# Ten row-statistics loads moved from SyncE's DMA queue to GpSimd's, in a hybrid attention layer

### What is the reference?

```python
h = rmsnorm(x, g_mix)
z = h @ w_in                      # q, k, v of 8 dilated heads, q, k, v of 8 forgetting heads, 8 gates
ya = dilated_attention(qa, ka, va)             # 8 heads, three (window, dilation) branches, ALiBi
log_f = log_sigmoid(gate + b_forget)
yf = forgetting_attention(qf, kf, vf, log_f)   # 8 heads, causal, + c[t] - c[s], c = cumsum(log_f)
x = x + concat(ya, yf) @ w_out
x = x + cross_attention(rmsnorm(x, g_xattn), rmsnorm(mem, g_mem))   # 4 heads
a = relu(rmsnorm(x, g_mlp) @ w_up)
x = x + (a * a) @ w_down
y = rmsnorm(x, g_final)           # rmsnorm: x * rsqrt(mean(x*x) + 1e-6) * g
```

### Which lines change?

The helper `natural_tile` and its ten calls leave SyncE's program. GpSimd's program issues the same ten loads, into the same two buffers, between its three memsets and its first subtraction. Tile 0 now waits until three half rows have their high part (`hT_hi_done` at 3), tile 1 until five have; tiles 2 to 9 wait for the square two before them, as they did. What is loaded, and what ScalarE and VectorE do and in which order, stays.

```diff
--- before.py
+++ after.py
@@ -538,12 +538,6 @@
                         else:
                             sp.dma_start(raws[0][:, HALF:D], unit_source(0)[:, 1, :]).then_inc(raw_loaded[0], 16)
 
-            def natural_tile(i):
-
-                if i >= 2:
-                    sp.wait_ge(n_sq, i - 1)
-                sp.dma_start(x_nat[i % 2][:], x_t[i] if i < TT else mem_t[i - TT]).then_inc(x_loaded[i % 2], 16)
-
             def gain(dst, g, done):
                 sp.dma_start(dst[:], g.rearrange("(a d) -> a d", a=1).to_broadcast([P, D])).then_inc(done, 16)
 
@@ -551,11 +545,9 @@
             xT_row(1)
             unit(1)
             xT_row(2)
-            natural_tile(0)
             sp.dma_start(ident[:], ident_c).then_inc(ident_loaded, 16)
             xT_row(3)
             unit(2)
-            natural_tile(1)
             xT_row(4)
             sp.dma_start(gate_raw[:], w_in_k[:, :, GATE_COL:GATE_COL + 8]).then_inc(gate_loaded, 16)
             sp.dma_start(b_col[:], b_forget.rearrange("(h a) -> h a", a=1)).then_inc(b_loaded, 16)
@@ -567,12 +559,8 @@
             xT_row(7)
             for n in range(6, 8):
                 unit(n)
-            for i in range(2, TT):
-                natural_tile(i)
             sp.dma_start(bias_k, bias_k_c).then_inc(bias_copied, 16)
             sp.dma_start(bias_q, bias_q_c).then_inc(bias_copied, 16)
-            for i in range(TT, TT + MT):
-                natural_tile(i)
             for n in range(8, U_K):
                 unit(n)
             unit(U_K)
@@ -1290,6 +1278,13 @@
             nc.gpsimd.memset(v_dil[0:HEAD, 0, :], 0.0).then_inc(v_zeroed, 1)
             nc.gpsimd.memset(gate_hl[:].bitcast(f32), 0.0).then_inc(gate_zeroed, 1)
 
+            for i in range(TT + MT):
+                if i < 2:
+                    pool.wait_ge(hT_hi_done, 3 + 2 * i)
+                else:
+                    pool.wait_ge(n_sq, i - 1)
+                nc.gpsimd.dma_start(x_nat[i % 2][:], x_t[i] if i < TT else mem_t[i - TT]).then_inc(x_loaded[i % 2], 16)
+
             def lows(a, b):
 
                 for n in range(a, b):
```

### Where does the old version spend its time?

How to read it: one execution, slowest core, us unless ns; L and a number is a source line. 1 busy time by engine, 2 the same in 40 slices (tenths; PEclk the granted TensorE clock), 3 DMA queues, 4 the chain that set the end, 5 groups by cost and what they waited for, 6 DMA issues and landing times.

```text
span 408.7 us, 5726 instructions; the slowest of 8 cores (407.4 to 408.7 us)
## 1 busy us (share of the span) xinstructions
PE 399.4 (98%) x2080; PEld 342.6 (84%) x2080; DVE 298.1 (73%) x461; ACT 287.4 (70%) x434; POOL 23.7 (6%) x19
## 2 busy tenths in 40 slices
PE   9999999999999999999999999999999999999994
PEld 8888788888878888999999998788887778888883
DVE  3535633357767777989999969884468899988594
ACT  3645768367478676889986664885456999988572
POOL 1000000005400220221000000000000000000000
PEclk9999999999999999999999999999999999999998
DMA  6999747842284202265249999999997999999601
GB/s 151 268 190 255 230 127 225 243 101 65 50 214 92 51 6 54 46 169 152 54 118 265 275 299 279 325 273 278 314 328 232 309 329 316 306 338 322 237 4 51
DMA packets 57946, 81.15 MB, mean 199 GB/s; under 512 B 6272, under 2 KB 31184, under 8 KB 57776
## 3 DMA queue, kind: packets, MB, share of 16 engines
q1 hardware_dynamic: 57792, 80.73, 67.7%
q0 software_dynamic: 128, 0.07, 0.1%
HBM read 80.19 MB, written 0.89 MB: 198 GB/s over the span
## 4 chain that ended last, share of the span: by engine, by line
PE 87%; DVE 5%; ACT 5%; issue 2%; ACTq 0%; POOL 0%; DVEq 0%; POOLq 0%
PE psG L753 16%; PE psO L1012 9%; PE psG L648 5%; PE psG L649 5%; PE psG L650 5%; ACT w_hi L1060 3%; PE psO L788 3%; PE psS L776 3%; PE psG L997 2%; PE psG L998 2%; PE psG L996 2%; PE psO L844 2%; PE psO L846 2%; PE psO L845 2%; DVE w_lo L1323 2%
## 5 line engine op out<-in xcount | busy, mean ns | idle before, releaser
L1323 DVE TENSOR_TENSOR w_lo<-raw,w_hi 128x1024 fp32r<-128x1024 f32 (+1 forms) x119 | 138.6, 1210 | 34.0 <-ACT w_hi L1060 33.8
L1060 ACT ACTIVATE w_hi<-raw 128x1024 fp32r<-128x1024 f32 (+1 forms) x126 | 126.9, 1048 | 27.5 <-DMA raw<-in_w_in 18.7
L753 PE MATMUL psG<-hT_hi,w_hi 128*128 128x512 f32 (+1 forms) x128 | 46.7, 365 | 0.0
L753 PE MATMUL psG<-hT_hi,w_lo 128*128 128x512 f32 (+1 forms) x128 | 45.7, 357 | 0.0
L753 PE MATMUL psG<-hT_lo,w_hi 128*128 128x512 f32 (+1 forms) x128 | 45.6, 356 | 0.0
L1299 POOL TENSOR_TENSOR w_lo<-raw,w_hi 128x1024 fp32r<-128x1024 f32 x8 | 20.1, 2518 | 163.0 <-ACT w_hi L1060 163.0
L1165 ACT ACTIVATE k_hh<-k_scaled 64x512 fp32r<-64x512 f32 (+1 forms) x32 | 18.1, 565 | 14.9 <-DVE k_scaled L1445 14.7
L753 PEld LDWEIGHTS psG<-hT_hi,w_lo 128*128 128x128 f32 x128 | 24.0, 188 | 2.6
L753 PEld LDWEIGHTS psG<-hT_lo,w_hi 128*128 128x128 f32 x128 | 24.1, 188 | 2.2
L753 PEld LDWEIGHTS psG<-hT_hi,w_hi 128*128 128x128 f32 x128 | 24.1, 188 | 2.2
L996 PE MATMUL psG<-w_hi,aT_hi 128*128 128x512 f32 x64 | 25.3, 396 | 0.3 <-ACT a_sq L1260 0.3
(11 more groups left out here) (247 smaller groups left out, 909.4 us busy)
## 6 DMA issues: line engine op xcount, KB each, us to landing
raw<-in_w_up SPq DMA_DIRECT2D x32, 512.0 KB, 16.0
raw<-in_w_down SPq DMA_DIRECT2D x32, 512.0 KB, 16.3
raw<-in_w_in SPq DMA_DIRECT2D x23, 512.0 KB, 6.4
xT<-in_xT SPq DMA_DIRECT2D x16, 256.0 KB, 8.2
x_nat<-in_x SPq DMA_DIRECT2D x8, 512.0 KB, 6.6
raw<-in_w_out SPq DMA_DIRECT2D x8, 512.0 KB, 12.6
raw<-in_w_xv SPq DMA_DIRECT2D x8, 512.0 KB, 13.1
raw<-in_w_xq SPq DMA_DIRECT2D x8, 512.0 KB, 16.8
```

What stands on the lines that cost most here:

```text
L753: mm = nc.tensor.matmul(dst, w[:, tile(k)], h[:, k, tok], start=(r == 0), stop=(r == 3 * KT - 1))
L1060: nc.scalar.activation(dst, src, ACT.Copy, scale=scale).then_inc(done, 1)
L1323: nc.vector.tensor_tensor(dst, src, hi.bitcast(f32), ALU.subtract).then_inc(done, 1)
```

### What were the times without the change?

| | |
|---|---|
| median of 3 runs | 411.8 us (410.63 to 411.81) |
| the profiled execution | 410.68 us, span 408.7 us on its slowest core |
| spans of the 8 cores | 407.4 to 408.7 us, clock 0.995 to 0.999 |
| PE, PEld busy | 399.4 us (98%), 342.6 us (84%) |
| DVE, ACT, POOL busy | 298.1 us (73%), 287.4 us (70%), 23.7 us (6%) |
| chain that ended last | PE 87%, DVE 5%, ACT 5%, issue 2% |
| DMA | 81.15 MB, mean 199 GB/s; the hardware queue q1 67.7% of 16 engines' span, the software queue q0 0.1% |
| x_nat loads | 10 of 512 KB, on q1, 3.2 to 10.5 us from issue to landing |

### What happened to the run time?

New time over old: 1.0045, so close to no change.

The changed kernel took 413.81 us (median of 18 runs, lowest 411.7), the kernel before 411.2 us (lowest 410.63) beside it. The ratio is 1.0045, 95% interval 1.0033 to 1.0056, so on 411.2 us the change costs 1.9 us: 413.1 us. (Both sides had some runs disturbed over whole dies, which lift the median of 413.81; the ratio leaves them out.)

What follows compares the result with a forecast made beforehand. The prediction took TensorE, busy for all of 20 to 40 us, to bound the kernel. It added 1.4 us of new stall, from a possible 2 us, to 411.8 us: 413.2 us, 411.0 to 415.5 in 8 cases of 10.

Steps and rivals of the forecast that it cites:

- No gain from a freed queue: SyncE's queue: nothing taken off it, including 22.85 us held by six natural tiles, lies on the path; gain close to zero.
- a trade of order: First stage: tiles 2 and 3 start near 19 and 26 us, ahead of turned rows 5 and 6, causing a new TensorE stall.
- A delay of about 3 us for rows 5 and 6: DMA engines, 19 to 33 us: 1 MB more makes turned rows 5 and 6 land about 3 us later.
- The stall before row 6 that was forecast: TensorE at row 6: margin 1.0 us, and a 3 us delay brings the total stall to 2 us.
- the 1.5 us forecast before row 5: TensorE at row 5: margin 1.5 us, and a 3 us delay stalls it for 1.5 us.
- The mis-sized term: DMA engines: 1 MB at 253 GB/s is 4.1 us of traffic, of which the free tenth takes about 1 us.
- the free tenth: DMA engines, 90 to 100% busy in 19 to 33 us: the free tenth takes about 1 us of the added traffic.
- The rival: Two queues keep the DMA engines fuller, the margins hold, time stays at 411.6 us; chance of within 0.3% was 0.45.
- room for rows 2 and 3: Tile 0 starts later and leaves room to rows 2 and 3, so part of the delay may be absorbed; 1.4 us taken.

### Why was the prediction right, and which step missed?

The first stage multiplies turned rows (128 features of every token each, split by ScalarE and VectorE) with weights; the natural tiles are loaded only to be squared for the norms. The prediction was that TensorE is never idle in this stage, so that freeing SyncE's queue gains nothing; that natural tiles 2 and 3, on GpSimd's queue, load some 18 us earlier, ahead of turned rows 5 and 6; and that this pushes those rows past their margins and costs 1.4 us, 413.2 us.

**The main cause.** The change takes tiles 2 and 3 (1 MB) out of the order of SyncE's queue and puts them into 20 to 40 us, where the DMA engines were already 90 to 100% busy with the rows and weights that TensorE consumes next. The diff's issues on GpSimd's queue are only the means. Two runs show it. With nothing on GpSimd's queue and just these two tiles issued early by SyncE, the kernel took 1.0045 of the time before (1.0030 to 1.0060), the same as the change (1.0045). With the change kept and just these two tiles given back to SyncE at their old place it took 0.9983 (0.9964 to 1.0003), and TensorE didn't stop between 13 and 110 us. That second run was on a chip with less clock early on, where TensorE needs each row 1 to 2 us later; its rows 4, 5 and 6 were ready on the latest core at 28.9, 34.0 and 39.7 us, and the full clock needs them at 28.99, 34.43 and 39.87. So the first run shows that the two early tiles are enough for the loss; that they are all of it is shown at the lower clock only. GpSimd's queue as such isn't the cause: with all ten tiles on it, but tiles 2 and 3 cut to 32 KB each, the kernel took 0.9987 (0.9962 to 1.0011) on that same chip.

**No gain from a freed queue: right.** TensorE was full from 20 to 40 us and nothing that SyncE issues sooner can shorten that. After the change SyncE reached the later weights at 39.8 us on core 6, where before it reached them at 66.7, and the time got no better.

**The mechanism, a trade of order: right. Its size: too high.** A delay of about 3 us for rows 5 and 6 was forecast from 1 MB at 253 GB/s less the tenth of the engines that was free. With the change they were ready only 1.2 and 2.1 us later than before (medians of the cores): tile 2 was issued at 20 us, but tile 3 only at 26 to 29 us, beside row 5's loads. The stall before row 6 that was forecast stands on cores 3 and 5, 1.7 and 1.8 us; the 1.5 us forecast before row 5 came on no core. The mis-sized term was in part the rate. On core 6, from 10 to 40 us, the tiles moved 2.10 MB in 19.1% of the engines' time, which is 366 GB/s, and SyncE's queue 5.76 MB in 79.7%, 241 GB/s. By the tiles' own rate their 1 MB takes an estimated 2.9 us and not 4.1, so 1.9 us after the free tenth. (With the two tiles early on SyncE's own queue rows 5 and 6 were 3.0 and 4.1 us later. There only tile 2 is issued ahead of row 5, half the bytes of the sum, so these 3.0 us don't confirm it.)

**The other side of the forecast.** The rival was that two queues keep the engines fuller and the margins hold. The engines did move more, 7.87 MB from 10 to 40 us on core 6 against 6.97 before, at about the same busy share; the margins didn't hold.

The Trainium skill, page "DMA: Bandwidth & Descriptors", section "Issuing engines are not separate DMA queues", says that loads run on the same 16 DMA engines and interleave whichever engine started them. The trace agrees: on core 6, from 10 to 40 us, GpSimd's queue took 19.1% of the engines' time and SyncE's 79.7%, full together as SyncE's was alone before (99.2%). After, then before:

```profile
q1 hardware_dynamic: 8816, 5.76, 79.7%
q0 software_dynamic: 576, 2.10, 19.1%
...
q1 hardware_dynamic: 9200, 6.95, 99.2%
```

**The step that missed: tiles 0 and 1.** Their later start was counted as relief (room for rows 2 and 3, and the reason to take 1.4 us in place of 2). There was no relief: rows 2 and 3 were ready at 16.6 and 21.7 us, against 16.2 and 20.2 before (medians). It is the other way round: ScalarE works down one list, and the squares of tiles 0 and 1 stand in it before rows 3 and 4. On the slowest core tile 1 was issued 1.9 us later and landed 12.0 us after its issue instead of 9.2, so its square began 4.7 us later, and the longest stall, 2.1 us, fell before row 4, which the prediction didn't name. Before the change row 4 was ready at 26.4 us (median) and needed at 28.99. The later start of tiles 0 and 1 alone takes 2.0 us of that with tiles 2 and 3 given back, and 2.5 and 2.6 us in two kernels that held tiles 2 and 3 back on GpSimd's queue. Mostly that isn't enough to stop TensorE, but in those two, at the full clock, row 4 was ready on the latest core at 29.8 and 30.0 us, and single cores stopped, for up to 1.23 us before row 4 and in one case 1.73 us before row 3. With tile 2's bytes beside tile 1's, row 4 is ready at 29.1 us, hardly later, but at 31.1 on the latest core. Yet tiles 0 and 1 aren't what the loss rests on: given back to SyncE, with tiles 2 and 3 still early, the kernel took 1.0056 (1.0033 to 1.0079), and TensorE stopped before rows 5 and 6 instead. Which row is late changes from core to core; that the engines are full doesn't. So it is partly luck that the measured 413.1 us agrees with the 413.2 us of the prediction. The kernel before was counted at 411.8 us and came out at 411.2, while the change cost 1.9 us and not 1.4; and the delay was put too high (3 us, against 1.2 and 2.1 us for rows 5 and 6), while a stall that was left out took its place.

**What delaying the tiles does.** Holding tiles 2 and 3 back on GpSimd's own queue didn't cure it. It made 1.0142 (1.0123 to 1.0161) when SyncE was free to issue four later units of weights (2 MB) beside them, with TensorE stopped up to 4.3 us before the half tile, the product behind the last row. With SyncE made to wait as the tiles had made it wait, and the two tiles a little earlier, it was 1.0054, and 1.0067 with tiles 0 and 1 back on SyncE's queue too. Of the places tried with all their bytes, only the old one, behind unit 7 of the weights in SyncE's queue, cost nothing. There the order of the queue lets the urgent loads go first; on another queue a tile shares the engines from the moment of its issue.

**What stays open.** Whether the changed kernel (1.0045) and the one with the first two tiles back (1.0056) differ can't be told within their intervals. The changed kernel wasn't run on the chip with less clock, so the ratio of 0.998 for its cure rests, for the full clock, on the times at which rows were ready. What the later start of tiles 0 and 1 costs by itself at the full clock, between nothing and the 1.7 us that one core showed, was not timed apart from other changes. So part of what the cure gave back may be lost again at the full clock.

### What carries over to other kernels?

- When the DMA engines are full, one queue's order is a schedule. A load moved to another queue doesn't overtake for free: ask which loads it now shares with, and compare each one's margin (ready to used) with the bytes put ahead of it over their own rate in the trace.
- Moving a load also frees the queue it left: look at what that queue issues next, and whether that competes with the moved load.
- An engine that works down a list passes the lateness of an unimportant load (a square for a norm) on to the important item behind it.

### What did the runs show of the hardware that was not expected?

- How long 512 KB take from issue to landing hangs on the other loads in flight: 3.6 to 12.0 us on core 6 after the change, and 14.0 us on one core of the kernel in which SyncE issued 2 MB beside tiles 2 and 3.
- A load on GpSimd's queue isn't slow in itself: its issue kept GpSimd 0.53 to 0.71 us, and with tiles 4 to 9 on it the kernel took the time before (0.9985, 0.9960 to 1.0010).
- How fast the engines move bytes hung on what was loaded: 366 GB/s of the engines' time for the natural tiles (3.6 KB a packet on average) and 241 GB/s for the turned rows and weights beside them (0.65 KB a packet), on core 6 from 10 to 40 us.
- The granted clock of the first 30 us was 0.91 to 0.92 on cores 0 to 3 and 0.95 to 0.96 on cores 4 to 7 in all three kernels profiled on one chip, and 1.00 on every core in the eight other profiles; the kernel before took 417.29 us on that chip and 411.2 in the main comparison.
